# Quarter-row token gathers, block transposes on VectorE and scatter-added expert rows in a two-layer hybrid MoE trunk

## What was changed

A gather now brings 32 slots as 128 quarter rows of 1 KB: partition 32q+s holds quarter q of slot s's row. VectorE transposes the 128x256 tile in 32x32 blocks straight to the operand of the gate/up matmuls; the host permutes the rows of the gate/up weights to fit. TensorE's transposes and both copies out of PSUM go. The down result is multiplied by the slot's routing weight as it leaves PSUM, and GpSimd scatter-adds its 128 quarter rows into a DRAM accumulator (`acc0`, zeroed early; `acc1`, which holds the residual rows in layer 1). Combining is a plain load and a transpose in layer 0; in layer 1 the accumulator is copied to the output, and the last item's rows, summed with gathered accumulator rows on VectorE, are scattered over it. Routing weights are computed ahead of the slot matmul, and a second small matmul and some VectorE operations make the indices for quarter rows.

```diff
 # routing, TensorE
-                    last = pe.matmul(PS[:, 6, 0:NBMAX], oh_row[:, k, t, :], oh_blk[:, k, t, :], start=(n_ == 0),
+                    last = pe.matmul(PS[:, 6, 0:2 * NBMAX], oh_row[:, k, t, :], w_and_blk(k, t), start=(n_ == 0),
                                      stop=(n_ == len(jobs_) - 1))
                 last.then_inc(S("slot_ps"), 1)
+                pe.wait_ge(S("slot_v"), L + 1)
+                pe.matmul(PS[:, 6, 128:128 + 8 * NBMAX], sel_rep, slot_q, start=True, stop=True).then_inc(S("slot_ps"), 1)
 # experts, TensorE
-                def x_transposes(k):
...
-                        last = pe.transpose(PS[:, c // 4, (c % 4) * P:(c % 4) * P + n], xg(item_par(L, k))[0:n, c * P:(c + 1) * P],
-                                            ident[0:n, 0:n])
                 def gate_up(g):
+                    pe.wait_ge(S("xT_d"), g0 + g + 1)
...
-                            last = pe.matmul(PS[32 * q:32 * q + 32, 2 + g % 2, 0:2 * P], xT(item_par(L, k))[:, a:a + SUB],
+                            last = pe.matmul(PS[32 * q:32 * q + 32, 2 + g % 2, 0:2 * P], xT(g0 + g)[:, c * SUB:(c + 1) * SUB],
                                              gate_up_cols(ring_e(L, r), c, q), start=(c == 0), stop=(c == DC - 1))
+                            if L and g == gt and c == 0 and q == 0:
+                                last.then_inc(S("past_tail"), 1)
 # experts, VectorE
+                def x_blocks(g):
+                    n = g0 + g
+                    dve.wait_ge(S(f"xg_in{n % 4}"), 16 * (n // 4 + 1))
+                    if n >= 2:
+                        dve.wait_ge(S("gu_ps"), n - 1)
+                    dve.transpose(xT(n), xg(n)).then_inc(S("xT_d"), 1)
...
+                    y = dve.scalar_tensor_tensor(out=ysb(n), in0=PS[:, 5 + g % 2, 0:256], scalar=wslot[:, a:a + 1], in1=gate_sub,
+                                                 op0=mul, op1=mul)
+                    if k == NI[L] - 1:
+                        link(y)
+                        dve.wait_ge(S("pre_in"), 32)
+                        y = dve.tensor_tensor(ysb(n), ysb(n), acc_rows(sub), ALU.add)
+                    y.then_inc(S("y_a"), 1)
 # experts, ScalarE (layer 0)
-                        for q in range(4):
-                            act.dma_start(y_item(k)[0:SUB * n, q * 256:(q + 1) * 256].rearrange("(b s) c -> s b c", s=SUB), ...
+                    act.activation(ysb(n), PS[:, 5 + g % 2, 0:256], ACT.Copy, scale=wslot[:, a:a + 1]).then_inc(S("y_a"), 1)
 # experts, GpSimd
+                def gather(g):
+                    n, a = g0 + g, slot_col(*SUBS[L][g])
+                    if n >= 4:
+                        pool.wait_ge(S("xT_d"), n - 3)
+                    pool.indirect_dma_start(
+                        out=xg(n), out_offset=None, in_=dram["f_rows"],
+                        in_offset=bass.IndirectOffsetOnAxis(ap=xidx[:, a:a + 1], axis=0)).then_inc(S(f"xg_in{n % 4}"), 16)
+                def scatter(g):
...
+                    elif sub == 0:
+                        sums_landed(g)
+                    last_item = L and k == NI[L] - 1
+                    if last_item and sub == 0:
+                        for q in range(2):
+                            ...                # gather of the accumulator's rows, S("pre_in")
+                        pool.sem_inc(S("acc_done"), 1)
+                    pool.wait_ge(S("y_a"), n + 1)
+                    if last_item:
+                        if sub == 0:
+                            pool.wait_ge(S("out_all"), 16)
+                        pool.indirect_dma_start(
+                            out=out_rows, out_offset=bass.IndirectOffsetOnAxis(ap=yidx[:, a:a + 1], axis=0), in_=ysb(n), in_offset=None,
+                            bounds_check=4 * SEQ - 1, oob_is_err=False).then_inc(S("out_last"), 16)
+                        return
+                    pool.indirect_dma_start(
+                        out=acc, out_offset=bass.IndirectOffsetOnAxis(ap=yidx[:, a:a + 1], axis=0), in_=ysb(n), in_offset=None,
+                        compute_op=ALU.add).then_inc(S(f"y_sc{n % 4}"), 16)
+                def run(ga, gb):
+                    for g in range(ga, min(ga + 4, gb)):
+                        gather(g)
+                    for g in range(ga, gb):
+                        if g + 4 < gb:
+                            gather(g + 4)
+                        scatter(g)
+                run(0, gt)
+                pool.wait_ge(S("xT_d"), g0 + gt)
+                sums_landed(gt)
...            # tail loop: gathers, scatter-adds, then
+                    pool.wait_ge(S("t_y"), tail_at(TAIL_Y, L, lo, i, TAIL_Y[L]))
+                if L:
+                    run(gt, NS[L])
 # combine of layer 0
+                    for t in range(NT):
+                        sp.dma_start(acc_row(t), token_rows_of("acc0", t)).then_inc(S(f"x_in{t // 2}"), 16)
-                        for k in range(TOPK):
-                            last = pe.matmul(PS[...], r12(t, k)[:, c * P:(c + 1) * P], w_diag(k, t), ...)
+                        last = pe.transpose(PS[...], acc_row(t)[:, c * P:(c + 1) * P], ident)
 # end, SyncE
+            sp.wait_ge(S("acc_done"), 1)
+            sp.dma_start(out[0], dram["acc1"][0:4 * SEQ, :].rearrange("(t a) b -> t (a b)", a=4)).then_inc(S("out_all"), 16)
+            sp.wait_ge(S("out_all"), 16)
+            sp.wait_ge(S("out_last"), 32)
```

More of the change, by code:

```diff
@@ L71 @@
 C_SEL = C_KEY + EXP
-C_START = C_SEL + 20
-C_W = C_START + LAYERS * NBMAX
+C_START = C_SEL + 32
+C_ROW = C_START + LAYERS * NBMAX
+C_W = C_ROW + 9
 FIXED = 2
@@ L119 @@
 M_Y = M_D[1] + FC * D
-assert M_Y + 2 * D <= M_GU[2] and M_GU[2] + 2 * DC * FF <= ARENA
+assert M_Y + 2 * D <= M_GU[2] and 1888 + P <= 2 * D and M_GU[2] + 2 * DC * FF <= ARENA
 COL_B, COL_G, COL_W = 0, LAYERS * 48, LAYERS * (48 + 2 * DC)
@@ L229, in build @@
         dram = {}
-        for nm, shape, dt in (("f_rows", (N + 1, D), F32),
-                              ("y_rows", (NBMAX * P, D), F32), ("v_rows", (SEQ, GW), F32), ("cum_rows", (4 * NT, 2 * P), F32)):
+        for nm, shape, dt in (("f_rows", (4 * (N + 1), D // 4), F32),
+                              ("acc0", (4 * (N + P), D // 4), F32), ("acc1", (4 * (SEQ + P), D // 4), F32), ("v_rows", (SEQ, GW), F32), ("cum_rows", (4 * NT, 2 * P), F32)):
             dram[nm] = nc.dram_tensor(nm, shape, dt).ap()
@@ L567, in build @@
         TAIL_G = [n // SUB for n in TAIL_ROWS]
-        TAIL_PE = [2 * n + 1 for n in TAIL_G]
-        TAIL_DVE = [2 * TAIL_G[0] + 1, 3 * TAIL_G[1] + 1]
+        TAIL_PE = [2 * n for n in TAIL_G]
+        TAIL_DVE = [3 * TAIL_G[0], 4 * TAIL_G[1]]
         TAIL_ACT = [2 * TAIL_G[0], TAIL_G[1]]
+        TAIL_Y = [16 * n for n in TAIL_G]
+        TAIL_DVE_ORDER = [[("x", 0), ("x", 1), ("up", 0), ("hT", 0), ("x", 2), ("up", 1), ("hT", 1), ("up", 2), ("hT", 2)],
+                          [("x", 0), ("x", 1), ("up", 0), ("hT", 0), ("up", 1), ("hT", 1), ("y", 0), ("y", 1)]]
         TAIL_E, TAIL_I = [EXP - 1, 12], [NI[0], 12]
@@ L574, in ring_e, with slot_col, ring_uses @@
             return pos + 1 if pos >= TAIL_E[L] else pos
[L576 to L588, removed]
+        def slot_col(k, sub):
+            return sub * NBMAX + k
+        def ring_uses(n, j):
+            return (n + 3 - j) // 4
         def slot_loads(n, L, pos):
@@ L604, in tail_mark, with tail_dve @@
         def tail_mark(L, what, n):
[L606 to L612, removed]
+            return 2 * (L + 1) + 1 + n + (TAIL_G[L] if what == "dn" else 0)
+        def tail_dve(L, what, s):
+            return TAIL_DVE_ORDER[L].index((what, s)) + 1
         modrow_at = [(A_F + 8192, A_C + 12288), (A_F + 8128, A_F + 8640), (A_F + 8192, A_F + 8704)]
@@ L718, in r6, with xg, xT, acc_rows @@
             return r_(168 + 6 * k, 6)
[L720 to L724, removed]
+        def xg(n):
+            return ar(M_X + (n % 4) * 256, 256)
+        def xT(n):
+            return ar(M_X + D + (n % 2) * 256, 256)
+        def acc_rows(q):
+            return ar(M_X + D + 1280 + q * 256, 256)
         def silu_g(g):
-            return ar(M_X + 4 * D + (g % 2) * P, P)
+            return ar(M_X + D + 512 + (g % 2) * P, P)
         def hid_g(g):
-            return ar(M_X + 4 * D + 2 * P + (g % 2) * P, P)
+            return ar(M_X + D + 768 + (g % 2) * P, P)
         def hidT_g(g):
-            return ar(M_X + 4 * D + 4 * P + (g % 2) * P, P)
-        def ysb(par):
-            return ar(M_Y + par * D, D)
+            return ar(M_X + D + 1024 + (g % 2) * P, P)
+        def ysb(n):
+            return ar(M_Y + (n % 4) * 256, 256)
+        xidx = ar(M_Y + 1024, 4 * NBMAX).bitcast(I32)
+        yidx = ar(M_Y + 1168, 4 * NBMAX).bitcast(I32)
+        wslot = ar(M_Y + 1456, 4 * NBMAX)
+        slot_q = ar(M_Y + 1600, 8 * NBMAX)
+        idx_f = ar(M_Y + 1600, 4 * NBMAX)
+        sel_rep = ar(M_Y + 1888, P)
+        w_blk = r_(1220, TOPK * NT * NBMAX).rearrange("p (k t n) -> p k t n", k=TOPK, t=NT)
+        def w_and_blk(k, t):
```

(138 more changed lines are left out.)

202 lines of the change are left out of this document (75 added, 127 removed).

## What the kernel has to compute

```python
def _moe_dispatch(h, expert_idx, expert_w, w_gate, w_up, w_down):
    ...  # slot_tok, slot_w: token and weight of each slot; slots are grouped by expert
    h_pad = jnp.concatenate([h, jnp.zeros((1, d), h.dtype)], axis=0)
    def run_block(args):
        tok, e = args
        xb = h_pad[tok]
        return (jax.nn.silu(xb @ w_gate[e]) * (xb @ w_up[e])) @ w_down[e]
    y = lax.map(run_block, (slot_tok.reshape(n_blocks, MOE_BLOCK), block_e)).reshape(cap, d)
    out = jnp.zeros((n_tok + 1, d), h.dtype).at[slot_tok].add(y * slot_w[:, None])
    return out[:n_tok]

h_lat = h_lat + mod_l[5] * y_lat       # and the same for the context tokens in layer 0
```

## Baseline

| | before |
|---|---|
| time, median of 3 runs | 1881.44 us (1874.78 to 1884.34) |
| the profiled execution, its own time and its span | 1883.74 us, 1881.9 us |
| TensorE busy, instructions | 1739.8 us (92%), 15832 |
| VectorE, ScalarE, GpSimd busy | 783.7, 544.8, 130.2 us |
| chain of work that ended last, TensorE and DMA | 79% and 6% of the span |
| L1526, gate/up matmuls | 6080, 350.5 us busy |
| L1543, down matmuls | 3040, 184.9 us busy |
| expert stage of layer 0, of layer 1, by the chain | 698 to 1022 us, 1591 to 1855 us |
| HBM read, written | 323.13 MB, 40.42 MB |

### Its profile

One profiled execution on the slowest core, in us unless ns is written; L12 is line 12 of the kernel. 1 busy time (PEld: TensorE's weight loads), 2 busy tenths in 40 slices (PEclk: granted clock), 3 DMA queues, 4 the chain that ended last, 5 costly groups with the idle time before them and its releaser, 6 DMA issues.

```text
span 1881.9 us, 36691 instructions
## 1 busy us (share of the span) xinstructions
PE 1739.8 (92%) x15832; PEld 1121.7 (60%) x15832; DVE 783.7 (42%) x1661; ACT 544.8 (29%) x1202; POOL 130.2 (7%) x126
## 2 busy tenths in 40 slices
PE   6999999889889989999999899999899898998973
PEld 3554558667654656665655755548577685666642
DVE  4334744678931451111111552734678425221113
ACT  3113223557620321111110523223567323000000
POOL 0001300000011000000000101200000110000001
PEclk8999999999989999999999899999899999999987
DMA  9623110292151788688998613101000408999996
GB/s 378 244 70 104 56 34 23 61 298 68 43 204 68 285 304 351 240 310 341 394 391 341 210 37 104 55 24 57 23 1 1 181 1 303 371 395 397 379 401 231
DMA packets 156202, 365.94 MB, mean 194 GB/s; under 512 B 11984, under 2 KB 74632, under 8 KB 155784
## 3 DMA queue, kind: packets, MB, share of 16 engines
q1 hardware_dynamic: 132920, 321.62, 45.6%
q0 software_dynamic: 6640, 23.60, 3.8%
q10 hardware_dynamic: 16480, 18.36, 2.8%
HBM read 323.13 MB, written 40.42 MB: 193 GB/s over the span
## 4 chain that ended last, share of the span: by engine, by line
PE 79%; DVE 8%; DMA 6%; ACT 4%; issue 2%; SPq 1%; POOL 0%; ACTq 0%; POOLq 0%; DVEq 0%
PE ps L1526 16%; PE ps L1083 16%; PE ps L1543 8%; PE ps L1386 7%; PE ps L1067 6%; PE ps L1193 4%; PE ps L1227 3%; DMA arena<-in_moe_w_gu 3%; PE ps L1259 3%; PE ps L1251 2%; PE ps L1023 2%; DMA arena<-in_w_mod 1%; DVE att_small L2328 1%; PE ps L1507 1%; PE ps L1571 1%
## 5 line engine op out<-in xcount | busy, mean ns | idle before, releaser
L1526 PE MATMUL ps<-arena 128*32 128x256 f32 x6080 | 350.5, 383 | 13.2 <-DMA arena<-in_moe_w_gu 11.8
L1083 PE MATMUL ps<-arena 128*128 128x256 f32 (+3 forms) x1056 | 338.1, 476 | 0.0
L1526 PEld LDWEIGHTS ps<-arena 128*32 128x32 f32 x6080 | 207.8, 111 | 138.8 <-issue 17.6
L1083 PEld LDWEIGHTS ps<-arena 128*128 128x128 f32 x1056 | 196.9, 190 | 123.6 <-issue 110.6
L2797 DVE TENSOR_TENSOR arena<-ps,arena 128x128 f32<-128x128 f32 x95 | 27.7, 291 | 410.1 <-ACT arena L2028 410.1
L1543 PE MATMUL ps<-arena 128*32 128x256 f32 x3040 | 184.9, 384 | 8.5 <-issue 5.7
L1543 PEld LDWEIGHTS ps<-arena 128*32 128x32 f32 x3040 | 100.9, 111 | 69.9 <-issue 9.4
L1386 PE MATMUL ps<-arena 128*128 128x256 f32 (+1 forms) x512 | 140.3, 434 | 2.0 <-DVE arena L2426 2.0
L2028 ACT ACTIVATE arena<-ps 128x128 f32<-128x128 f32 x95 | 26.3, 277 | 375.7 <-PE ps L1526 375.7
L1193 PE MATMUL ps<-arena 32*128 32x256 f32 (+5 forms) x528 | 130.0, 506 | 3.1 <-ACT arena L1863 2.3
L1918 ACT ACTIVATE arena<-ps,att_small 128x768 f32<-128x768 f32 (+2 forms) x160 | 123.1, 772 | 24.3 <-DVE att_small L2328 23.3
(11 more groups left out here) (380 smaller groups left out, 1973.2 us busy)
## 6 DMA issues: line engine op xcount, KB each, us to landing
arena<-in_moe_w_gu SPq DMA_DIRECT2D x32, 4096.0 KB, 19.2
arena<-in_moe_w_down SPq DMA_DIRECT2D x32, 2048.0 KB, 15.5
arena<-in_w_mod SPq DMA_DIRECT2D x24, 2048.0 KB, 17.5
y_rows<-zeros_t SPq DMA_DIRECT2D x2, 9216.0 KB, 36.8
arena<-in_w_in SPq DMA_DIRECT2D x6, 2048.0 KB, 7.8
arena<-in_w_in SPq DMA_DIRECT2D x8, 1024.0 KB, 5.6
y_rows<-arena ACTq DMA_DIRECT2D x80, 96.0 KB, 7.3
arena<-in_w_out SPq DMA_DIRECT2D x4, 1536.0 KB, 8.1
```

What stands on the lines that cost most here:

```text
L1083: last = pe.matmul(PS[:, 4 + k % 2, lo:ch[2]], aT[:, c, t * P:(t + 1) * P], wbuf[:, j % 2, c, lo:ch[2]], start=(c == 0), stop=(c == DC - 1))
L1526: last = pe.matmul(PS[32 * q:32 * q + 32, 2 + g % 2, 0:2 * P], xT(item_par(L, k))[:, a:a + SUB], gate_up_cols(ring_e(L, r), c, q), start=( ...
```

## Expected

It took gapless TensorE in layer 0, and full DMA engines in layer 0's second half and nearly all of layer 1, as limits; -9 + 4 + 6 + 4 - 5 - 8 = -8 us gave 1873 us, range 1848 to 1900 us.

## Timing with the edit

Run time went up by 1.9%.

| | before | after |
|---|---|---|
| time, median of 4 runs each | 1882.82 us | 1917.61 us (1916.77 to 1918.38) |
| ratio after / before | | 1.0193, 95% interval 1.0166 to 1.0221 |
| span of the profiled execution | 1881.9 us | 1915.7 us |

What follows compares the result with a forecast made beforehand.

Steps and rivals of the forecast that it cites:

- the sum: Whole kernel: transposes, scatter-adds, routing, combine and end added as -9 + 4 + 6 + 4 - 5 - 8 = -8 us.
- strongest counter-case: Both expert stages and the end: scatter-adds cost twice the stores, gathers behind the tail idle TensorE; 25 us more, 1898 us.
- The scatter-adds' load on the DMA engines: Expert stages: adds also read, half as much again as the stores' work; plus 4 us in layer 0, 6 in layer 1.
- The transposes: TensorE's transposes in the expert stages: some 15 us in layer 0, 9 credited; about nothing given back in layer 1.
- Routing: Routing in both layers: a longer chain, about 2 us each, plus 4 us.
- The combine and the end: Layer 0's combine, whole-row loads and half the TensorE work: minus 5 us; kernel's end, about 28 against 36 us: minus 8.

## Afterwards

### Why the prediction missed: the order on GpSimd

The prediction was 1873 us, in a range of 1848 to 1900 us; the kernel took 1917.6 us, 2% slower than before.

**The step that failed** is the sum: it has no term for the order of work on GpSimd. It priced each transfer that was added or taken out, and left out that gathers and scatter-adds now share one stream, in which a wait for landed sums holds up every gather behind it. In the changed kernel GpSimd waits 8.1 us behind the last scatter-add until all sums have landed, only then issues the tail's gathers, and TensorE stands still for 21.6 us in layer 0 and 25.8 us in layer 1. Against the kernel before, the two tails cost 22.1 and 27.7 us, and 11.9 us of that come back behind the second; that leaves 37.9 us, more than the whole loss of 33.8 us. This is the main cause, and it is shown from both sides. With the tail's gathers moved ahead of the last three scatter-adds, and nothing else moved, the ratio to the kernel before fell from 1.0193 to 1.0038, some 29 us. The old kernel, with its tail's gather held until the stores had landed, waited 19.8 and 18.4 us there and took 18.7 us more.

The waits for landed sums have a reason, as two adds can go to one token's row; no run here took them out. The Trainium skill, DMA: Bandwidth & Descriptors, section "Two DMAs through the same engine are not ordered", says that the ordering a kernel has is the completion semaphore, and that the issuing engine is to wait for it before a dependent DMA. But that binds the scatter-adds to each other, not the gathers to the scatter-adds. The same page of the Trainium skill, section "Rules for kernel authors", says to issue a DMA early and to wait on its semaphore late. The trace agrees: with layer 0's tail gathers issued from 994.6 us on and not from 1018.1 us, TensorE's wait for the rows was 0.8 us.

**The prediction's strongest counter-case** had a part of it: it named gathers behind the tail that wait for the tail's sums, in layer 1, and came to 1898 us with scatter-adds at twice the cost of the stores, which the packets below bear out. The wait behind the tail was 9.5 us. It did not see that the tail's own gathers wait in the same way, in both layers.

**The scatter-adds' load on the DMA engines** was named rightly, and mis-sized: they were put at half as much work again as the stores that they replace, 4 us of time in layer 0 and 6 us in layer 1. In the traces the old stores of result rows are 12,800 packets of 1 KB with a mean of 48 ns, 38 us of all 16 engines; the scatter-adds are 12,544 packets of 1 KB with a mean of 109 ns, 86 us, 2.2 times as much. With plain writes in their place layer 0's stretch ahead of the tail took 289.9 us instead of 304.1, and layer 1's 189.6 us instead of 202.9: 14.2 and 13.3 us. GpSimd's queue took 124 us of all engines with adds and 73 us with writes, at nearly the same bytes; the writes go four rows to a packet of 4 KB, so its packets fell from 19,104 to 9,888. The Trainium skill, Collectives: The Full Stack, section "The bandwidth ceiling: the fold count and why AG ≠ RS ≠ AR", says of ReduceScatter that it is slow not for the arithmetic of its add but because the add needs two source reads. The 109 against 48 ns for packets of one size would fit that, but no trace here shows the second read: the bytes of the queue and those read from HBM are the same with layer 1's adds and with writes there.

**The transposes** were sized rightly at some 15 us in layer 0: the stretch ahead of its tail went from 305.5 to 289.9 us where writes replaced the adds. With the adds it was 304.1, so the 9 us credited to them, less 4 us for the adds, became 1.4 us. Their gain went into the adds. In layer 1 "about nothing" from the transposes and 6 us for the adds came out nearly right in the sum (plus 7.8 us), and that by luck: both terms were larger, 5.5 us given (195.1 to 189.6 us) and 13.3 taken.

**Routing** was put at 4 us for both layers; from its first matmul to the first gate/up matmul it grew from 37.4 to 40.7 us in layer 0 and from 31.7 to 37.5 us in layer 1, 9.1 us.

**The combine and the end** held: minus 5 and minus 8 us were forecast, minus 7.0 and minus 10.8 measured.

With every gather issued in time and the adds kept, the kernel took 1876.5 us, 0.25% under the kernel before (interval 0.05 to 0.45%), close to the 1873 us. So the forecast was about the time of this arrangement without its GpSimd order, not of the kernel as it stood, and even there it is near by luck: by the runs with plain writes the transposes gave 21 us ahead of the tails in place of the 9 credited, and the adds took 27.5 us in place of 10.

### What to carry to other kernels

When transfers move to another issuing engine, write down that engine's stream in order and ask of every wait in it which later issue it holds up and who starves by that; here a wait meant for scatter-adds held gathers, for 47 us of idle TensorE. Place loads ahead of waits that don't concern them. Price an add into DRAM as more than a write (here 109 ns of a DMA engine for a row of 1 KB, against 48 ns in the old stores), and where the DMA engines are full, set it against what TensorE is to gain.

### What the runs showed of the hardware

- A scatter-add of 128 rows of 1 KB took GpSimd 1.59 us to issue, a plain scatter of the same rows 0.99 us, as a gather does:

```profile
L2998 POOL DMA_INDIRECT acc<-arena x93: 1552/1588/1623, 711.5 to 1893.2; - x93
```

```profile
L2998 POOL DMA_INDIRECT acc<-arena x93: 969/987/1001, 708.9 to 1884.3; - x93
```

  The first row is of the changed kernel, the second of the one with plain writes (minimum, median and maximum in ns).
- On the DMA engines a scatter-add's row of 1 KB is a packet of its own, 109 ns on the mean, where a packet of 1 KB in the old stores took 48 ns; plain scatters of the same rows went in packets of 4 KB, as gathers do, 172 ns on the mean.
- An idle TensorE cost a little more than the idle time. In the 21.6 us ahead of layer 0's tail the granted clock was 0.56 on the mean, mostly its lower level of 1.2 GHz, and the tail's 192 gate/up matmuls behind it took 12.93 us; with 0.8 us of idle time ahead of them they took 10.57 us:

```profile
1027.01 12.93 PE L1563 MATMUL ps<-arena 128*32 128x256 f32 x192 [21.62 <-DVE arena L2825]
```
